# Expert loop of a routed MLP: the waits of its weights and of its gathers, and the spare rows of its lists

## The edit

Before, the loop's loads wait for the down products of pass 13, and besides for the passes that read the two slots. After, the 2 MB of gate and up weights wait only for the gate products of the passes that read the slot (`gated`), and the 1 MB of down weights for the down products. The number of passes, `quad_over`, is now worked out by VectorE, with two more instructions, and put into `more_i`. GpSimd no longer waits for the scatter of pass 13 before the loop's first gather. Instead of one spare row for all lists there is one for each list in `yrows_d` (48 rows) and one for each two lists in `hrows_d` (24 rows, set to zero in one transfer), which takes one more VectorE instruction.

```diff
--- before.py
+++ after.py
@@ -585,8 +585,8 @@
         steps_i = sb("steps_i", [1, 1], I32)
         powers_d = nc.dram_tensor("powers_d", [ST, P, 2 * T], F32, kind="Internal").ap()
         x_d = nc.dram_tensor("x_d", [P, KD, T], F32, kind="Internal").ap()
-        hrows_d = nc.dram_tensor("hrows_d", [T + 1, D], F32, kind="Internal").ap()
-        yrows_d = nc.dram_tensor("yrows_d", [2 * T + 1, D], F32, kind="Internal").ap()
+        hrows_d = nc.dram_tensor("hrows_d", [T + LISTS // 2, D], F32, kind="Internal").ap()
+        yrows_d = nc.dram_tensor("yrows_d", [2 * T + LISTS, D], F32, kind="Internal").ap()
 
         bank = [ctx.enter_context(nc.psum_tensor(f"bank{b}", [P, T], F32)) for b in range(8)]
 
@@ -859,19 +859,19 @@
 
             sp.wait_ge(planned, 2)
             more = sp.value_load(steps_i[0:1, 0:1], min_val=0, max_val=MAX_MORE - 1) + 1
-            free = [freed(e) for e in MORE_OVER]
-            sp.wait_ge(down_done, free[0] * 2)
+            quad_over = sp.value_load(more_i[0:1, 2, 2 * QUADS:2 * QUADS + 1], min_val=STEPS - 1, max_val=STEPS)
             sp.sem_inc(more_in, 16)
-            sp.wait_ge(down_done, free[1] * 2)
             sp.sem_inc(more_down_in, 16)
             with sp.Fori(0, more) as i:
                 e = sp.value_load(more_i[0:1, 0, bass.ds(i, 1)], min_val=0, max_val=NE - 1)
                 at = sp.value_load(more_i[0:1, 1, bass.ds(i, 1)], min_val=0, max_val=(FIXED_SLOTS - 1) * EXPERT_WORDS)
-                sp.wait_ge(down_done, i * 2 + 2 * (STEPS - 1))
+                sp.wait_ge(gated, i + quad_over)
                 sp.sem_inc(more_free, 1)
                 sp.wait_ge(more_in, i * 16 + 16)
                 sp.sem_inc(more_free, 1)
                 sp.dma_start(all_slots[:, bass.ds(at, KD * 2 * DE)], a["experts"][e, :, 0:KD * 2 * DE]).then_inc(more_in, 16)
+                sp.wait_ge(down_done, (i + quad_over) * 2)
+                sp.sem_inc(more_free, 1)
                 sp.wait_ge(more_down_in, i * 16 + 16)
                 sp.sem_inc(more_free, 1)
                 sp.dma_start(all_slots[:, bass.ds(at + KD * 2 * DE, 2 * D)], a["experts"][e, :, KD * 2 * DE:])\
@@ -1611,18 +1611,18 @@
             pool.wait_ge(pe_done, done2("w_out2", KD - 1))
             pool.memset(xg[0], 0.0).then_inc(spare_zero, 1)
             pool.wait_ge(spare_zero, 1)
-            pool.dma_start(hrows_d[T:T + 1, :], xg[0][0:1, :]).then_inc(hrows_out, 16)
+            pool.dma_start(hrows_d[T:, :], xg[0][0:LISTS // 2, :]).then_inc(hrows_out, 16)
             for tc in range(NQ):
                 pool.wait_ge(turned_out, 2 * (tc + 1))
                 pool.dma_start(hrows_d[tc * P:(tc + 1) * P, :], ht[tc]).then_inc(hrows_out, 16)
 
             def gather(rows, dst, done_):
                 pool.indirect_dma_start(dst, None, hrows_d, bass.IndirectOffsetOnAxis(rows.bitcast(U32), 0),
-                                        bounds_check=T, oob_is_err=False).then_inc(done_, 16)
+                                        bounds_check=T + LISTS // 2 - 1, oob_is_err=False).then_inc(done_, 16)
 
             def scatter(rows, src, done_):
                 pool.indirect_dma_start(yrows_d, bass.IndirectOffsetOnAxis(rows.bitcast(U32), 0), src, None,
-                                        bounds_check=2 * T, oob_is_err=False).then_inc(done_, 16)
+                                        bounds_check=2 * T + LISTS - 1, oob_is_err=False).then_inc(done_, 16)
 
             def copy_list(dst, src, count):
                 pool.tensor_copy(dst, src).then_inc(list_copied, 1)
@@ -1642,7 +1642,6 @@
                     if p >= 2:
                         pool.wait_ge(y_out[p % 2], (p - 2) // 2 * 16 + 16)
                     scatter(scatter_list[:, p - 1:p], yo[(p - 1) % 2], y_out[(p - 1) % 2])
-            pool.wait_ge(y_out[(STEPS - 2) % 2], STEPS // 2 * 16)
             pool.wait_ge(planned, 2)
             more = pool.value_load(steps_i[0:1, 0:1], min_val=0, max_val=MAX_MORE - 1) + 1
             pool.wait_ge(listed, 3)
@@ -2879,12 +2878,16 @@
             r_do(dve.tensor_copy(more_i[:, 2, 0:2 * QUADS], words[0:1, 0:2 * QUADS]))
             r_do(dve.scalar_tensor_tensor(used, second, 2.0, used, ALU.mult, ALU.max))
             r_do(dve.tensor_tensor(row, used, of_plan("passes"), ALU.add))
+            over = [slice(EXPERT_AT[e], EXPERT_AT[e] + 1) for e in MORE_OVER]
+            r_do(dve.tensor_tensor(need[:, 0:1], row[:, over[0]], row[:, over[1]], ALU.add))
+            r_do(dve.tensor_scalar(more_i[:, 2, 2 * QUADS:2 * QUADS + 1], need[0:1, 0:1], float(1 - STEPS), None, ALU.add))
             dve.tensor_copy(more_i[:, 3, :], row[0:1, :]).then_inc(planned, 1)
             r_do(dve.tensor_scalar(steps_i[:], to_here[0:1, QUADS - 1:QUADS], 1.0, -1.0, ALU.max, ALU.add))
             r_do(dve.tensor_copy(more_i[:, 1, :], of_plan("more_at")[0:1, :]))
+            r_do(dve.tensor_scalar(pad[:], c2("index")[:, 0:LISTS], float(2 * T + 1), c2("spare"), ALU.add, ALU.mult))
 
             dve.wait_ge(pe_done, done2("lists", 0))
-            r_do(dve.tensor_scalar(pad[:], bank[2][:, 0:LISTS], 0.0, c2("spare"), ALU.is_equal, ALU.mult))
+            r_do(dve.scalar_tensor_tensor(pad[:], bank[2][:, 0:LISTS], 0.0, pad[:], ALU.is_equal, ALU.mult))
             r_do(dve.scalar_tensor_tensor(scatter_list[:], bank[2][:, 0:LISTS], -1.0, pad[:], ALU.add, ALU.add))
             dve.tensor_scalar(gather_list[:], scatter_list[:], 1, None, ALU.logical_shift_right).then_inc(listed, 1)
 
@@ -3089,7 +3092,7 @@
     put2("falling", NE - np.arange(NE)[None, :])
     put2("index", np.arange(P)[None, :])
     put2("partition", i[:, None])
-    put2("spare", np.where(i == P - 1, 2 * T + 1, 0)[:, None])
+    put2("spare", (i == P - 1)[:, None])
     a["con2"] = con2
     member, quad = np.divmod(np.arange(NE), QUADS)
     at, takes = np.array(QUAD_AT + [LISTS - 1])[quad], np.array(SINGLES + [0])[quad]
```

## The computation

```python
g_top, g_sel = lax.top_k(softmax(xt @ w_rg + b_rg), 1)
e_top, e_idx = lax.top_k(softmax(logits_of_group(g_sel)), 2)
w = g_top * e_top / jnp.sum(e_top, axis=-1, keepdims=True)
for e in range(N_EXPERTS):                       # 32
    h = silu(xt @ w_gate[e]) * (xt @ w_up[e])    # 1024 -> 256
    y = y + combine[:, e:e + 1] * (h @ w_down[e])  # 256 -> 1024
```

## Where the time went without the edit

| | |
|---|---|
| median of 3 runs | 2097.79 us (2096.59 to 2099.66) |
| time of the profiled execution | 2098.96 us |
| its span | 2095.8 us |
| PE busy | 1912.5 us (91%) |
| DVE busy | 1279.2 us (61%) |
| POOL busy | 775.4 us (37%) |
| transfers, mean of the span | 133 GB/s |

### Its profile

The page is one execution under the profiler, slowest core; times in us unless marked ns, Lnnn a source line. Parts: engine busy times, 40 slices in busy tenths (PEclk is TensorE's granted clock), DMA queues, the critical chain, the costliest instruction groups (busy, mean ns, idle before and its releaser), DMA issues.

```text
span 2095.8 us, 26053 instructions
## 1 busy us (share of the span) xinstructions
PE 1912.5 (91%) x8932; PEld 1348.5 (64%) x8933; DVE 1279.2 (61%) x2067; ACT 748.9 (36%) x1273; POOL 775.4 (37%) x1231
## 2 busy tenths in 40 slices
PE   7998899999999998988999999889999899697874
PEld 5873467888887785456888888667766468332332
DVE  7566667668844637567667864689974785311113
ACT  4256734334422336653334432322235532110000
POOL 0325766676400004676676620066632020111110
PEclk9999999999999999999999999999999998798997
DMA  4210122332233311122333222233321172699975
GB/s 163 91 64 21 61 91 101 111 109 96 91 111 118 121 66 49 41 77 84 111 111 120 92 99 97 94 121 121 111 86 66 41 281 113 229 389 424 421 318 196
DMA packets 42538, 278.02 MB, mean 133 GB/s; under 512 B 7194, under 2 KB 7578, under 8 KB 20544
## 3 DMA queue, kind: packets, MB, share of 16 engines
q1 hardware_dynamic: 31248, 237.66, 30.2%
q0 software_dynamic: 10176, 27.40, 3.5%
q10 hardware_dynamic: 1008, 11.53, 1.4%
HBM read 262.29 MB, written 23.60 MB: 136 GB/s over the span
## 4 chain that ended last, share of the span: by engine, by line
PE 76%; DVE 10%; DMA 7%; ACT 4%; issue 2%; POOL 0%; SPq 0%; ACTq 0%; POOLq 0%; DVEq 0%
PE bank L934 11%; PE bank L935 11%; PE bank L936 11%; DMA all_slots<-in_experts 4%; PE bank L1147 3%; PE bank L1149 3%; PE bank L1148 3%; PE bank L1423 3%; PE bank L1069 2%; PE bank L1083 2%; PE bank L1178 2%; PE bank L1179 2%; PE bank L1180 2%; PE bank L1426 1%; PE bank L1044 1%
## 5 line engine op out<-in xcount | busy, mean ns | idle before, releaser
L934 PE MATMUL bank<-h_high,w_high 128*128 128x512 f32 x1040 | 409.2, 393 | 17.0 <-ACT h_high L1799 12.5
L935 PE MATMUL bank<-h_low,w_high 128*128 128x512 f32 x1040 | 406.4, 391 | 0.0
L936 PE MATMUL bank<-h_high,w_low 128*128 128x512 f32 x1040 | 406.3, 391 | 0.0
L1687 ACT ACTIVATE w_high<-extra 128x2048 fp32r<-128x2048 f32 (+2 forms) x97 | 169.7, 1750 | 284.8 <-DVE w_low L2194 284.8
L2191 DVE TENSOR_SCALAR extra<-ring 128x2048 int32<-128x2048 int32 (+2 forms) x97 | 111.3, 1147 | 210.5 <-PE bank L936 114.3
L934 PEld LDWEIGHTS bank<-h_high,w_high 128*128 128x128 f32 x1040 | 196.3, 189 | 64.7 <-ACT w_high L1687 14.1
L935 PEld LDWEIGHTS bank<-h_low,w_high 128*128 128x128 f32 x1040 | 196.3, 189 | 41.0 <-issue 0.7
L936 PEld LDWEIGHTS bank<-h_high,w_low 128*128 128x128 f32 x1040 | 196.2, 189 | 41.2
L2194 DVE TENSOR_TENSOR w_low<-ring,extra 128x2048 fp32r<-128x2048 f32 (+2 forms) x97 | 204.6, 2110 | 3.3
L1148 PE MATMUL bank<-act_low,w_high 128*128 128x512 f32 x264 | 102.9, 390 | 0.0
L1816 ACT ACTIVATE work<-bank,par 128x512 f32<-128x512 f32 x88 | 66.1, 772 | 76.5 <-PE bank L936 76.5
(11 more groups left out here) (581 smaller groups left out, 4110.5 us busy)
## 6 DMA issues: line engine op xcount, KB each, us to landing
all_slots<-in_experts SPq DMA_DIRECT2D x29, 2048.0 KB, 18.3
ring<-in_w_ffn_in SPq DMA_DIRECT2D x44, 1024.0 KB, 4.9
all_slots<-in_experts SPq DMA_DIRECT2D x30, 1024.0 KB, 23.7
ring<-in_w_ffn_out SPq DMA_DIRECT2D x32, 704.0 KB, 4.0
ring<-in_w_feature SPq DMA_DIRECT2D x14, 1024.0 KB, 4.8
ring<-in_w_rest SPq DMA_DIRECT2D x9, 1024.0 KB, 4.9
ring<-in_w_out SPq DMA_DIRECT2D x8, 1024.0 KB, 5.0
powers_d<-work POOLq DMA_DIRECT2D x16, 512.0 KB, 3.2
```

The lines of the kernel that those rows point to most:

```text
L934: pe.matmul(dst, high[:, at], h_high[:, k, :], start=p == 0, stop=False)
L935: pe.matmul(dst, high[:, at], h_low[:, k, :], start=False, stop=False)
L936: return pe.matmul(dst, low[:, at], h_high[:, k, :], start=False, stop=p == KD - 1)
L1687: act.activation(w_high[par_][:, lo:words], w_part[par_][:, lo:words], ACT.Copy).then_inc(w_split, 1)
```

## Timing with the edit

Change in run time: -0.33%.

| | before | after |
|---|---|---|
| median | 2097.79 us (2096.59 to 2102.24, 7 runs) | 2090.75 us (2089.81 to 2095.65, 7 runs) |
| ratio | | 0.9967, 95% interval 0.9956 to 0.9979 |
| profiled execution | 2098.96 us | 2089.81 us |
| its span | 2095.8 us | 2087.8 us |

The kernel is faster by 7.0 us, by the interval 4.4 to 9.2 us.

The account below looks back on a forecast made before the run. The prediction took a chain of waits, not an engine, to bound the kernel where the change acts. 2097.8 - 9.9 (0.9 of it for half of the clock's part) + 0.6 gave 2088.5 us, between 2084.5 and 2093.0.

Parts of the forecast that it names:

- The sum: The forecast's total for the kernel: 2097.8 - 9.9 + 0.6 us, the 9.9 holding 0.9 for half of the clock's part.
- The part is bound by a chain of waits: From pass 13's scatter to the last group at 2058.07 us, waits and not an engine set the time.
- The gather leaves right behind the issue of the scatter: Loop's gather: issued near 2029 instead of 2037.93, same 10.69 us, landing at about 2040 instead of 2048.6.
- The gate product would start near 2030 instead of 2035: Loop's gate product: weights leave at about 2011 instead of 2026, so it is over by about 2038 to 2039.
- The step from the gather's landing to the last group: Kept at 9.4 us, it sets the last group at 2049 instead of 2058: 9 us, perhaps 2 more from the clock.
- Three more VectorE instructions: Where the list is made, on the chain: three further steps at 0.2 to 0.3 us each, plus 0.6 us.
- The way to no gain: Gather queued behind the scatter in the heaviest transfers lands near 2048 as before: 2098.4 us; chances 0.10 within 0.2%, 0.04 slower.

## Review

### Why the time came out inside the forecast, and which step of it was off

The cause of the gain is the gather's wait. With the weights' waits put back and only the gather freed, the kernel took 0.9968 of the time before, as much as the whole change (0.9967). With the gather's wait put back and only the weights freed, it took 0.999 (0.998 to 0.9999), some 2 us. Freeing the weights on top of the gather brings nothing that these runs can tell from zero: TensorE stands idle for 5.62 us ahead of the loop's gate product without it, and for 6.49 us behind that product with it.

The forecast was 2088.5 us, 2084.5 to 2093.0; the time is 2090.75 us. The sum had the gather landing 2.8 us too early; the time fell inside all the same, as the range reached 4.5 us above the forecast. Its steps:

- *The part is bound by a chain of waits: scatter of pass 13 (10.12 us), then the gather (10.69 us), then the loop's down product, then the last group.* Right. After the change the scatter has left the chain, and from pass 13's gate product to the last group it is 40.77 us instead of 47.42.
- *The gather leaves right behind the issue of the scatter, takes 10.69 us as before, and lands near 2040 us.* This is the step that failed. It left earlier than said, at 2026.76 (2029 was said), but took 15.10 us. Counted from the end of pass 13's gate product it landed at 32.1 us, where 29.3 were forecast and 38.0 had been measured before: 5.9 us gained instead of 8.6. The old duration had been measured behind a finished scatter and later in the stream of weights; at the new place the gather stood behind a running scatter and beside 6 MB of the last experts' weights. Each of the two was taken away: with the gather issued ahead of the scatter, and 1.4 us earlier by that, it took 11.1 us; with the last weights held back it took 6.5 us. A scatter ahead and weights beside do not give 15.1 us by themselves: with the weights' waits put back the gather took 11.7 us, beside other loads (the packet counts at the end show the difference). The first gather of the expert part, with little beside it, took 4.4 us in the changed kernel. So a duration read under one neighbourhood was carried into another.
- *The gate product would start near 2030 instead of 2035 and be over by 2038 to 2039.* It started at 2028.47 and was over at 2035.5. That was right and brought nothing: TensorE then stood idle for 6.49 us until the gather landed. The forecast did not price the two freed waits apart; the gather's alone gave the same gain. The transfer rate does fall 7 us earlier, but the loads of the last two experts left at 2025.54 instead of 2028.9, just as the gather did.
- *The step from the gather's landing to the last group keeps its 9.4 us, or loses up to 2 us if the clock stays high.* It took 8.65 us. The clock did not stay high: after the idle stretch the changed kernel shows

```profile
2036.00:2038.00 2.00, 0.00 (x0) 0.00 (x0) 0.37 (x1) 0.00 (x0) 0.00 (x0) 1.00 1.00 426
2038.00:2040.00 2.00, 0.00 (x0) 0.00 (x0) 0.00 (x0) 0.00 (x0) 0.00 (x0) 0.61 0.97 406
2040.00:2042.00 2.00, 0.01 (x1) 0.02 (x1) 0.00 (x0) 0.00 (x0) 0.00 (x0) 0.50 1.01 418
2042.00:2044.00 2.00, 2.00 (x10) 1.97 (x10) 0.00 (x0) 0.61 (x2) 0.00 (x0) 0.50 1.00 418
```

  (stretch in us, length, busy time of TensorE, its weight loads, VectorE, ScalarE and GpSimd, then the granted clock as a share of 2.4 GHz, the transfers' share, GB/s). The clock falls from 1.00 to 0.50, 1.2 GHz, while TensorE is idle, and the turn and the down product behind it ran 1.96 and 5.53 us. With the gather ahead of the scatter the idle time was 1.1 us, the clock stayed at 1.00, and the same two ran 1.09 and 3.69 us. So the gather's extra time costs about 2.7 us once more behind it.
- *Three more VectorE instructions, plus 0.6 us.* Right: from the product that counts the rows of each expert to the issue of the first gather it is 18.15 us instead of 17.57.
- *The way to no gain: the gather lands only when the weights are through.* In part: it did take longer under them, but it does not wait for their end. Issued ahead of the scatter it landed at 2036.5, with the transfers at 402 GB/s then and at 418 GB/s still at 2042 to 2044 us.

The sum of what was measured in the two traces is -6.65 (stretch to the last group) + 0.58 (lists) - 0.06 - 0.44 = -6.6 us, against 7.0 us between the medians.

The Trainium skill, page "DMA: Bandwidth & Descriptors", section "Issuing engines are not separate DMA queues", says that transfers started by the scalar, sync or gpsimd engine run on the same 16 engines and interleave. The runs agree: the loads that SyncE issues stretch GpSimd's gather, 6.5 us without the last of them and 15.1 us with them. The same page, section "Two DMAs through the same engine are not ordered", says that descriptors of one queue on one engine start in order but are pipelined. In the three kernels in which the gather left 2.1 us behind a running scatter (changed, weights' waits put back, last loads held back) it landed 6.2, 3.9 and 1.2 us behind that scatter, which agrees; the landings do not show the starts themselves.

### What to carry to other kernels

When a wait is taken away, cost the freed transfer at its new place: what runs beside it, and what stands ahead of it from the same issuing engine. A duration from the old place holds for its old neighbours only. And of two transfers that become ready together, issue first the one that something waits for: with the gather ahead of a scatter that nothing on the chain of waits needed before the end, the kernel took 0.9927 of the time before instead of 0.9967, with no other change. A load that is off the critical path may do harm by coming earlier, if it then runs beside the transfer that is on it: the gather took 15.1 us with the loop's weights early, and the last experts' with them, and 11.7 us without.

### What the runs showed of the hardware

A gather of 128 places took 4.4 us early in the expert part. The loop's gather took 6.5 us behind a scatter with few weights beside it, 8.5 us with the scatter landed and the weights nearly through, 10.7 us before the change with the scatter landed and all the weights running, 11.1 us ahead of the scatter with the last experts' weights beside it, and behind a running scatter 11.7 us (weights' waits put back) and 15.1 us (changed kernel). The landing in the changed kernel hardly moved the transfer rate, which was 367 to 446 GB/s in every 2 us from 2026 to 2044.

What a gather gets beside the loads shows in the packets of the two queues, GpSimd's (gathers and scatters) and SyncE's (loads). In the changed kernel they moved 117 and 128 packets from 2028 to 2034 us, and 97 and 100 from 2035 to 2039, SyncE's of 15 to 16 KB on average. With the weights' waits put back they moved 173 and 178 packets from 2034 to 2038, SyncE's of 8 KB. So beside the loads GpSimd's queue got about one packet for each packet of the loads in these stretches, and the size of those packets set its pace: 20 to 24 packets per us beside the large ones, 43 beside the small ones. With the last loads held back it moved 340 packets from 2031 to 2035, 85 per us, beside 6 of SyncE's. This fits the gather's 11.7 and 15.1 us behind a running scatter: SyncE's packets were of 8 KB from 2034 to 2038 in the one run and of 14 KB on average in the other. No run changed the size of the packets alone.
